# A split wait ahead of the second MLP product, and five more warm-up products

**Trace summary.** The page is one execution under the profiler, slowest core; times in us unless marked ns, Lnnn a source line. Parts: engine busy times, 40 slices in busy tenths (PEclk is TensorE's granted clock), DMA queues, the critical chain, the costliest instruction groups (busy, mean ns, idle before and its releaser), DMA issues.

```text
span 983.1 us, 14897 instructions; the slowest of 8 cores (981.2 to 983.1 us)
## 1 busy us (share of the span) xinstructions
PE 966.0 (98%) x6086; PEld 914.4 (93%) x6086; DVE 624.8 (64%) x894; ACT 469.2 (48%) x760; POOL 15.8 (2%) x33
## 2 busy tenths in 40 slices
PE   8999999999999999999999999999999999999997
PEld 7899999999999999999999999999988899988886
DVE  5776677666887446753576446756543465579886
ACT  5612233334568312761267114843333454478985
POOL 0000000010000000000000000000000010000000
PEclk9999999999999999999999999999999999999999
DMA  8511111151123311232023211231174082198995
GB/s 258 170 66 43 59 49 65 65 170 67 44 65 108 108 65 37 92 108 86 22 83 133 77 54 65 67 126 65 43 246 129 22 265 70 60 307 265 341 319 184
DMA packets 32516, 114.74 MB, mean 117 GB/s; under 512 B 3920, under 2 KB 5072, under 8 KB 32320
## 3 DMA queue, kind: packets, MB, share of 16 engines
q1 hardware_dynamic: 29808, 103.30, 32.1%
q0 software_dynamic: 2496, 10.47, 3.6%
q10 hardware_dynamic: 144, 0.02, 0.0%
HBM read 113.25 MB, written 0.52 MB: 116 GB/s over the span
## 4 chain that ended last, share of the span: by engine, by line
PE 98%; issue 1%; DMA 0%; DVE 0%; ACT 0%; SPq 0%; DVEq 0%; ACTq 0%
PE PS L516 41%; PE PS L529 22%; PE PS L686 20%; PE PS L804 5%; PE PS L876 2%; PE PS L521 2%; PE PS L866 1%; PE PS L853 1%; PE PS L851 1%; PE PS L571 1%; DMA M<-x_in 0%; PE PS L598 0%; PE PS L595 0%; PE PS L584 0%; PE PS L554 0%
## 5 line engine op out<-in xcount | busy, mean ns | idle before, releaser
L1003 ACT CAST W_hi<-raw 128x1024 fp32r<-128x1024 f32 x83 | 86.8, 1047 | 146.0 <-PE PS L516 115.4
L516 PE MATMUL PS<-A_hi,W_hi 128*128 128x320 f32 x640 | 146.2, 310 | 6.8 <-issue 6.8
L516 PE MATMUL PS<-A_hi,W_lo 128*128 128x320 f32 x640 | 145.8, 309 | 0.0
L516 PE MATMUL PS<-A_lo,W_hi 128*128 128x320 f32 x640 | 145.8, 309 | 0.0
L1346 DVE TENSOR_TENSOR W_lo<-raw,W_hi 128x1024 fp32r<-128x1024 f32 x83 | 101.3, 1220 | 29.9 <-ACT W_hi L1003 28.8
L516 PEld LDWEIGHTS PS<-A_hi,W_hi 128*128 128x128 f32 x640 | 106.8, 188 | 7.7 <-issue 7.7
L516 PEld LDWEIGHTS PS<-A_lo,W_hi 128*128 128x128 f32 x640 | 107.0, 188 | 0.0
L516 PEld LDWEIGHTS PS<-A_hi,W_lo 128*128 128x128 f32 x640 | 107.0, 188 | 0.0
L1695 DVE TENSOR_TENSOR M<-PS,R 128x640 f32<-128x640 f32 x32 | 26.4, 825 | 105.0 <-PE PS L516 105.0
L686 PE MATMUL PS<-G_lo,W_hi 128*128 128x320 f32 x256 | 79.0, 309 | 0.0
L686 PE MATMUL PS<-G_hi,W_hi 128*128 128x320 f32 x256 | 78.9, 308 | 0.0
(11 more groups left out here) (294 smaller groups left out, 2028.1 us busy)
## 6 DMA issues: line engine op xcount, KB each, us to landing
raw<-weights SPq DMA_DIRECT2D x129, 512.0 KB, 3.6
X<-weights SPq DMA_DIRECT2D x24, 512.0 KB, 11.9
in_g<-weights SPq DMA_DIRECT2D x16, 512.0 KB, 11.8
spare<-weights SPq DMA_DIRECT2D x9, 512.0 KB, 12.1
M<-weights SPq DMA_DIRECT2D x9, 512.0 KB, 12.1
M<-bias_in POOLq DMA_DIRECT2D x13, 320.0 KB, 9.0
X<-x_in SPq DMA_DIRECT2D x8, 320.0 KB, 9.9
X<-x_in POOLq DMA_DIRECT2D x8, 320.0 KB, 8.8
```

Source lines behind the costliest of these rows:

```text
L516: last = pe.matmul(PS[:, pair_of(c) + half, 0:width], w[:, P * k:P * (k + 1)], x[:, k, first + width * half:first + width * (half + 1)], s ...
L1003: act.copy(w_part(u, 0), landed_at(u)).then_inc(w_hi, 1)
```

**Old kernel.**

- time, median of 3 runs: 984.54 us (983.83 to 984.98)
- profiled execution: 984.89 us, span 983.1 us on the slowest core
- TensorE matmul busy: 966.0 us (98%)
- VectorE busy: 624.8 us (64%)
- ScalarE busy: 469.2 us (48%)
- HBM read: 113.25 MB, 116 GB/s over the span
- chain that ended last: TensorE 98%, issue 1%

**Reference program.**

```python
def squared_relu_mlp(h, w1, w2):
    return jnp.square(jax.nn.relu(h @ w1)) @ w2

for layer in range(DEPTH):            # DEPTH = 2, D_MODEL = 1024, D_FF = 4096
    h = rms_norm(x, mix_norm[layer])
    if layer % 2 == 0:
        x = x + retention_pool_mixer(h, ...)
    else:
        x = x + chunk_attention(h, ...)
    x = x + squared_relu_mlp(rms_norm(x, ffn_norm[layer]), w_ffn_in[layer], w_ffn_out[layer])
return rms_norm(x, final_norm)
```

**Modification.** The number of warm-up products goes from 9 to 14 (each is two instructions in the trace). The three waits ahead of the way down are taken apart: those for `c12_made` and `q_read` stand ahead of the second column unit, and that for `c21_made` is dropped (the eighth hidden tile is made from that result, and the first unit waits for that tile).

```diff
-WARM_UP = 9
+WARM_UP = 14
...
                 if fb == 0:
                     pe.wait_ge(r_ready, 2)
-                pe.wait_ge(c12_made, PAIRS_FB * (fb + 1))
-                pe.wait_ge(q_read, PAIRS_FB * (fb + 1))
-                pe.wait_ge(c21_made, PAIRS_FB * (fb + 1))
                 for n in range(KT):
                     i = 2 * KT * fb + KT + n
+                    if n == 1:
+                        pe.wait_ge(c12_made, PAIRS_FB * (fb + 1))
+                        pe.wait_ge(q_read, PAIRS_FB * (fb + 1))
                     col_unit(U_MLP0 + i, C_MLP0 + KT * fb + n, A_hi, A_lo, first=0,
                              ready=(lambda k, fb=fb: (a_ready, KT * fb + k + 1)) if n == 0 else None)
```

**After the run.** The edit saved 0.95% of the run time.

The kernel went from 984.98 us to 975.46 us (medians of five executions each; the four of after that count lie between 975.12 and 975.79 us). The ratio is 0.9905, 95% interval 0.989 to 0.992.

The account below looks back on a forecast made before the run. TensorE, busy for 98% of the span, was taken to bound the kernel almost everywhere. The sum was 984.54 - 7.0 (way down) - 2.4 (start) = 975.1 us, range 973.8 to 977.9 us.

Parts of the forecast that it names:

- the way down: Ahead of the four ways down: TensorE's idle waits vanish and the first unit goes ahead at once; saves 7.0 us.
- the start: At the kernel's start: without the idle gap, 13 half-pace products should run at the full clock; saves 2.4 us.
- The path to a slower kernel: A later stage with dense weight loads gives back 9.4 us; TensorE, waiting, loses clock, 2.5 us more: 987.0 us; slower 0.02.

**Why the prediction was right, and where its steps were off.**

**What caused the outcome.** TensorE waited at the head of each way down for one bank copy that its first unit does not need. With that one wait dropped and nothing else changed the kernel took 977.0 us, against 984.89 us: 7.9 of the 9.5 us of the whole change. The two waits that were moved to the second unit are worth nothing measurable: moved alone, they gave 984.31 us, with an interval that holds no change. The rest, about 1.5 us, is the longer warm-up's: with the one wait dropped and the old warm-up, the times from way up to way down were already those of the changed kernel (50.51 and 49.24 us), and what differed was the start (first key units as late as 53.7 us on a core, against 52.0 us). Without the dropped wait the longer warm-up brought nothing that can be told from noise (984.78 us).

**The size, met in part by luck.** The forecast of 975.1 us, 7.0 us off for the way down and 2.4 us for the start, met 975.46 us. By the medians of the kernels the first term was 7.9 us (interval 6.4 to 9.1 us) and the second 1.5 us: one 0.9 us too small, the other 0.9 us too large, and the two misses cancelled. The mechanism rested on TensorE being the limit all along, so that a gap that closes comes off the end whole. That part was no luck: from the first value product of the second layer both kernels take 272.8 to 272.9 us more, and nothing is given back.

**The way down** was put at 7.0 us. It is 7.7 us by the starts of the stages (from the first key unit to the first value product of the second layer, 655.95 us became 648.25 us), and 7.9 us by the time of the kernel with the one wait dropped. The reading of the mechanism was right (the first unit runs on through all eight hidden tiles, the last of which is ready about 1.6 us before its use), but the term was small: the idle time in the records (1.77 us at the first) leaves out that neighbouring matmuls overlap (before the gap each lasts 0.31 us in the records and the next starts 0.15 us after it). Between starts of stages, a way up that took 52.42 us now takes 50.51 us, and 51.06 us became 49.24 us in the later three.

**The start** was put at 2.4 us from 13 products at half pace on one core. On the slowest core the first key unit did come 2.3 us sooner (54.33 to 52.01 us). But this count was a property of that core in that execution: in the same trace the cores had from none (core 0) to 13 products at half pace, and core 0 lost 1.6 us later, after the first gap, where its granted clock was 0.64 on the mean over four us. Nor is it one and the same start on all cores: four (1, 2, 4 and 7) run at half pace from the first product, while three (3, 5 and 6) begin at 0.23 us, then fall to 0.43 us for seven or eight products, after 2.1 to 2.5 us of idle time (on core 3 the granted clock is 0.50 from 7.68 to 11.09 us). In the changed kernel no core starts slowly, and first key units lie between 51.4 and 52.0 us. The Trainium skill, "TensorE: Matmul & The Clock Gate", Part 1 (The HAM clock gate), says that the throttled state is the default, that activity releases it, and that the number of slow matmuls at a start varies from run to run with the phase; the trace agrees, with 0 to 13 slow products on eight cores of one execution.

**What the sum left out** is that the second half depends on the first: it adds the two as if each were worth its share. The dropped wait alone gave 7.9 us and the longer warm-up alone 0.1 us, together 9.5 us. The longer warm-up alone (984.78 us against 984.89 us) did quicken the start of all cores, to 51.5 to 52.6 us, but in the execution that was traced five of eight cores then lost 1.6 us after the first gap, which still stood, with pairs of products 0.53 us apart in place of 0.29 us. The slowest core had won 1.8 us and lost 1.6 us. In the two traces without the gaps (the changed kernel, and the one with only the wait dropped) no core has such a stretch there, and the start's gain reaches the end.

**The path to a slower kernel**, later stages with dense weight loads that give the gain back, did not come about. But its second half, idle time that costs TensorE its clock, is real: with the head of each way down made to wait 3.1 us longer, the kernel took 1005.5 us, 20.6 us more, of which the idle time itself explains 12.3 us. On its slowest core products after the gaps ran at a granted clock of 0.50, that is 1.2 GHz in place of 2.4 GHz, and lost 2.2 to 2.5 us each time. The Trainium skill, "TensorE: Matmul & The Clock Gate", "HAM oscillation — how this bites in real kernels", says that idle waits between bursts of matmuls can put the clock back to half; these runs agree, with 2.2 to 2.5 us lost per gap of 4.7 to 4.9 us on that core. The waits in its example are longer than 1.8 us; that some gaps of 1.8 us cost 1.6 us of clock as well is what these traces show beyond it.

**Open:** why only the first of the four short gaps cost clock in these traces, and only on some cores (one of eight before, five of eight with the longer warm-up, none of eight with the other two waits moved, where the gap was 1.56 us). A way down with gaps of other lengths wasn't tried, nor a warm-up of a length between 9 and 14, so that the runs do not tell how long it has to be, nor whether the start is quicker because TensorE works longer ahead of the first product or because it no longer stands idle there.

**What to carry to other kernels.**

Ahead of a stage, give each unit only the waits for the banks and tiles that this unit touches; a wait that a later wait implies anyway can be dropped whole, and here the one that ended last was the only one worth time. Price an idle stretch of a busy TensorE by the starts of the stages around it and by the pace of the products behind it, on all cores, not by the idle time alone. A change that keeps the clock up may be worth nothing as long as another idle stretch takes it away again, and something once that is gone, so test it with the other in place.

**What the runs showed of the hardware.**

- An idle gap of 1.8 us sometimes cost 1.6 us more: on core 0 of the kernel before, and on five cores with the longer warm-up alone, products ran at half pace for about 3.5 us, beginning on one of them more than 1 us after the gap's end. Gaps of 4.7 to 4.9 us did so after each of the four, on all cores of the one trace, at a cost of 1.3 to 2.6 us.
- At the very start a granted clock of 1.00 in a view need not mean full pace: before, 13 products from 7.5 to 13.2 us came 0.43 us apart on core 2, half the later pace of 0.23 us, while the profile's granted clock for that stretch reads 1.00. The trace of that core holds no record of the clock before 13.3 us, where the half pace ends, and the view counts time without a record as 1.00. Where there are records, stretches of half pace read 0.50. At a kernel's start the distance between products is the surer reading.
- Moving two waits that had long been met away from in front of a third shortened each of the four gaps by 0.15 to 0.2 us (52.42 to 52.21 us from way up to way down in the first block, 51.06 to 50.91 us in the later ones); why was not tested.
